# A decoder trunk on eight cores: normalisation, transposes and values later in the engines' lists

### What is the reference?

```python
h = x @ w_in + b_in
q, k, v, g_attn, u_pool, g_pool = jnp.split(h, SPLIT_POINTS, axis=-1)
a = banded_sink_attention(q, k, v, sinks, bias_hqk, valid) * silu(g_attn)   # window 128, 16 heads of 64
b = multiscale_pool(u_pool, w_pool, pool_scale) * silu(g_pool)             # windows 2, 4, 8, 16
mix = concat([a, b]) @ w_out
ple = sigmoid(x @ w_gate_ple) * (p_i @ w_ple)
x = layer_norm(DEEPNORM_ALPHA * x + mix + ple, ln_gain, ln_bias)
```

### What was edited?

Four keys become constants. The normalisation moves from 0.55 to 1.2 slots behind the scores, the transposes from 0.9 to 1.9 (their copy stays 0.12 behind), the values from 1.6 to 2.7 (AB stays 0.12 behind), and the wished place of the attention gates from 5.6 j + 3.2 to 5.6 j + 4.4. Instructions, buffers and waits are the same; only their order in the lists changes.

```diff
--- before.py
+++ after.py
@@ -33,6 +33,8 @@
 
 FIRST = 4
 NEG = -1.0e30
+NORM, TRANSPOSE, VALUES = 1.2, 1.9, 2.7
+GATE = 4.4
 
 PASSES = ((0, 1, 4), (0, 5, 4), (0, 9, 3), (1, 2, 5), (1, 7, 5), (2, 3, 4), (2, 7, 5), (3, 4, 3), (3, 7, 5))
 
@@ -90,7 +92,7 @@
         for j in range(8):
             if j:
                 want.append((5.6 * j - 0.9, "Q", j))
-            want.append((5.6 * j + 3.2, "GA", j))
+            want.append((5.6 * j + GATE, "GA", j))
         for g in range(4):
             want += [(11.5 * g + 3.2, "U", 2 * g), (11.5 * g + 5.2, "U", 2 * g + 1)]
             want += [(11.5 * g + 9.4, "GP", 2 * g), (11.5 * g + 11.4, "GP", 2 * g + 1)]
@@ -152,12 +154,12 @@
                 tensor.append((t, "S", p, j, i))
                 vector.append((t + 0.12, "score", p, j, i))
                 scalar.append((t + 0.3, "exp", p, j, i))
-                vector.append((t + 0.55, "norm", p, j, i))
-                tensor.append((t + 0.9, "T", p, j, i))
-                scalar.append((t + 1.02, "turn", p, j, i))
-                tensor.append((t + 1.6, "PV", p, j, i))
+                vector.append((t + NORM, "norm", p, j, i))
+                tensor.append((t + TRANSPOSE, "T", p, j, i))
+                scalar.append((t + TRANSPOSE + 0.12, "turn", p, j, i))
+                tensor.append((t + VALUES, "PV", p, j, i))
                 if i + 1 == P.group_of(i)[1]:
-                    vector.append((t + 1.72, "AB", p, j, P.groups.index(P.group_of(i))))
+                    vector.append((t + VALUES + 0.12, "AB", p, j, P.groups.index(P.group_of(i))))
         if not P.ends_layer:
             pool.append((t0 + 50.0, "carry", p))
         if P.heads_layer:
```

### What does the profiler show before the change?

One profiled execution on the slowest core, in us unless ns is written; L12 is line 12 of the kernel. 1 busy time (PEld: TensorE's weight loads), 2 busy tenths in 40 slices (PEclk: granted clock), 3 DMA queues, 4 the chain that ended last, 5 costly groups with the idle time before them and its releaser, 6 DMA issues.

```text
span 3084.1 us, 55195 instructions; the slowest of 8 cores (3062.8 to 3084.1 us)
## 1 busy us (share of the span) xinstructions
PE 2631.9 (85%) x17908; PEld 1437.2 (47%) x17908; DVE 1845.8 (60%) x3630; ACT 1190.7 (39%) x2533; POOL 447.8 (15%) x891
## 2 busy tenths in 40 slices
PE   5888888887779998989899888999889677899993
PEld 3433444344445555555555444455555444455551
DVE  2555566555555666466665667566655655566657
ACT  1433245414433544135541454245541444144422
POOL 1111111111111111111111111111111111111110
PEclk9999999999999999999999999999999989999996
DMA  8997878797787665655657677766557677977662
GB/s 132 166 163 140 144 128 156 125 155 127 136 136 135 107 103 102 115 100 102 106 96 127 103 117 125 132 112 113 100 96 121 115 125 127 152 121 118 116 112 89
DMA packets 157043, 377.36 MB, mean 122 GB/s; under 512 B 19808, under 2 KB 74592, under 8 KB 156768
## 3 DMA queue, kind: packets, MB, share of 16 engines
q0 software_dynamic: 124368, 334.48, 66.8%
q1 hardware_dynamic: 32400, 39.35, 4.2%
HBM read 699.81 MB, written 8.39 MB: 230 GB/s over the span
## 4 chain that ended last, share of the span: by engine, by line
PE 52%; DVE 22%; issue 12%; ACT 7%; DMA 5%; DVEq 1%; POOL 1%; ACTq 0%; SPq 0%; POOLq 0%
PE psum L485 42%; ACT sc L566 5%; DVE sc L748 4%; DVE nm L754 3%; DMA ws<-wO 3%; PE psum L360 3%; DVE sc L764 2%; DMA bt<-bias 2%; DVE x L842 2%; PE psum L348 2%; PE psum L388 2%; PE psum L455 1%; PE psum L376 1%; DVE uw L675 1%; DVE uw L669 1%
## 5 line engine op out<-in xcount | busy, mean ns | idle before, releaser
L485 PE MATMUL psum<-xb,ws 128*128 128x512 bf16 (+2 forms) x10448 | 1861.0, 324 | 0.0
L485 PEld LDWEIGHTS psum<-xb,ws 128*128 128x128 bf16 x10448 | 888.7, 99 | 687.2 <-issue 51.2
L485 PE MATMUL psum<-ab,ws 128*128 128x512 bf16 (+2 forms) x3328 | 545.8, 326 | 39.1 <-DMA ws<-wO 37.9
L566 ACT ACTIVATE sc<-sc,nm 128x257 bf16<-128x257 f32 x608 | 305.6, 505 | 609.2 <-DVE nm L754 608.2
L485 PEld LDWEIGHTS psum<-ab,ws 128*128 128x128 bf16 x3328 | 284.0, 99 | 297.7 <-issue 62.6
L360 PE MATMUL psum<-idb,sc 128*128 128x128 bf16 x1216 | 120.7, 223 | 286.9 <-DVE sc L764 252.8
L856 POOL DMA_DIRECT2D ws<-wA x305 | 161.5, 529 | 1268.5 <-PE psum L485 941.0
L748 DVE TENSOR_TENSOR sc<-psum,bt 128x512 f32<-128x512 f32 x304 | 208.7, 687 | 132.9 <-PE psum L348 132.3
L573 ACT ACTIVATE pt<-psum 128x512 bf16<-128x512 bf16 x304 | 180.8, 595 | 252.2 <-PE psum L360 251.5
L580 ACT ACTIVATE tt<-x 128x640 f32<-128x640 f32 (+2 forms) x135 | 88.3, 654 | 460.1 <-DVE x L779 460.1
L360 PEld LDWEIGHTS psum<-idb,sc 128*128 128x128 bf16 x1216 | 76.7, 98 | 379.7 <-issue 369.8
(11 more groups left out here) (93 smaller groups left out, 2223.2 us busy)
## 6 DMA issues: line engine op xcount, KB each, us to landing
ws<-wA POOLq DMA_DIRECT2D x306, 512.0 KB, 6.2
ws<-wG POOLq DMA_DIRECT2D x144, 512.0 KB, 6.1
ws<-wO POOLq DMA_DIRECT2D x144, 512.0 KB, 6.9
bt<-bias SPq DMA_DIRECT2D x72, 256.0 KB, 5.6
we<-wE POOLq DMA_DIRECT2D x144, 64.0 KB, 5.8
x<-xT SPq DMA_DIRECT2D x32, 256.0 KB, 9.0
outT<-x SPq DMA_DIRECT2D x16, 320.0 KB, 2.2
wp<-wP POOLq DMA_DIRECT2D x36, 128.0 KB, 6.2
```

The lines of the kernel that those rows point to most:

```text
L485: mm = pe.matmul(PS(base + lo, base + hi), lhsT=W[:, dc, :], rhs=src[:, lo:hi], start=(m == 0), stop=(m == DC - 1))
L566: act.activation(out=s.bitcast(BF16)[:, 0:257], in_=s[:, 0:257], func=AF.Exp, bias=NM[:, b, h:h + 1], accum_out=DEN[:, b, h:h + 1]).then_i ...
```

### How fast was the old version?

| | |
|---|---|
| median of 3 runs | 3090.37 us (3083.96 to 3091.17) |
| the profiled execution, its own time | 3085.63 us |
| its span, first to last instruction of the slowest core | 3084.1 us |
| spans of the eight cores | 3062.8 to 3084.1 us |
| mean granted clock of the eight cores | 0.959 to 0.965 |

### What did the forecast say?

Bound: the tensor engine's 452 us idle, 274 of it transposes waiting, mostly for the normalisation. 274 - 29 - 30 - 23 + 10 = 202 us off 3084 gives span 2882, time 2888 us; own range 2835 to 2920.

### What happened to the run time?

Faster: a run takes 6.3% less time than it did.

The changed kernel takes 2895.7 us (median, 2888.6 to 2896.4) against 3089.7: a ratio of 0.937, 95% interval 0.935 to 0.939. Times here are of executions in which neither die ran at a lower granted clock than the other, except for the last kernels (from "One more half slot" on), whose chip gave none, so that they and the kernels beside them are compared by the slowest core of its undisturbed die. The forecast was 2888, its own range 2835 to 2920. The time fits; several terms of the sum do not, and the rest of this document is about them.

The account below looks back on a forecast made before the run.

Parts of the forecast that it names:

- T's waits gone: Transposes of a block's probabilities, one slot later: of 274 us of waits, 29 stay at pass starts and 30 elsewhere.
- PV's waits: Values matmuls behind their copy on the scalar engine: cover 1.3 us (four blocks) or 4.1 (five), cost put at nothing.
- more waits for weights: Weight loads late as the tensor engine speeds up: 13 us in pass 0, 5 in each three-block pass, 23 us lost.
- clock and busy time: Shorter waits lower the tensor engine's clock less often: 43 us of clock, halved twice, 10 us back; bounds 0 and 21.
- Pass starts: First transposes of eight passes, behind the layer-norm chain: 46 us of waits, of which 29 stay.
- The normalisation's place: Normalisation 0.65 slots later on the vector engine costs about 1.3, 1.8, 2.2 us; transposes gain 2.0, 2.5, 3.1 net.
- L376 stays without waits: Sign that the forecast is right: the values matmuls (PV) still never wait.
- the rival: Values wait behind the next block's exponentials in four- and five-block passes; decides from 0.8 us a block; 3272 us, chance 0.05.
- the rival's 188 us: Three-block attention stage at the output stage's pace, 50 x 3.75 us; in the rival of 2942 us, chance 0.18.
- A clock that falls with density: Rival: the clock falls as the tensor engine gets denser; change lost under 0.89, 3372 us at 0.81; chance 0.03.
- Nothing comes of it: Rival: the vector engine is the limit, transposes wait as long at their new place; 3090 us, chance 0.06.
- weights take most of it back: Rival: weight loads limit three-block attention stages to 206 us and pass 0 gains nothing; gain 148, 2942 us; chance 0.18.

Follow-up runs that it names:

- One more half slot: Transposes at 2.4 and values at 3.2 slots instead of 1.9 and 2.7, against the changed kernel: 2917.9 us against 2888.1.

### Why was the prediction right, and where it was not?

The main mechanism was right: T was late by the chain on DVE and ACT, and one slot more covers most of it. The forecast span was 2882, the measured one 2894.8. But that the sum came so near is in good part luck, as errors of up to 54 us in its terms had opposite signs. From 202 us forecast to 189 measured (by the table above; T's 285.7 there holds 12 us put down to other releasers than the 274):

| term | forecast | measured | effect on the gain |
|---|---|---|---|
| T's waits gone | 274 - 29 - 30 = 215 | 237 | +22 |
| PV's waits | 0 | 34.7 | -35 |
| new waits at S, E, M and chunks | 0 | 53.9 | -54 |
| more waits for weights | 23 | 1.3 | +22 |
| clock and busy time | 10 | 42.6 | +33 |
| all else | 0 | 1.0 | -1 |

**T.** T's waits fell to 48.8 us where I left 59, and by line to 23.0 for L766 where I said under 80. Pass starts kept 13.8 us at T and 11.6 at S, 25.4 together, against 29 forecast for T alone: the size held, the place only half. The 21.1 us that the earlier trace rows put down to ACT L539, and I to a gate, were waits for the normalisation too: in the 9.21 us one, L764 ended at 2407.02 and L539 merely after it, at 2407.11. I did not see that with one slot the scores of block 1 move ahead of the transposes of block 0 and meet the wait for their bank first.

**The normalisation's place.** I reckoned that it takes 1.3 to 2.2 us of each slot gained and that enough is left. The run with the normalisation put back shows what this costs: 21 us and more. That part of the change works against the rest, as T's waits show, 46.8 us with it and 12.0 without.

**PV, the step that failed most plainly.** "L376 stays without waits" was wrong: 34.7 us. The mechanism stood among the rivals, with its place, and "what lies between on ACT may use it" of the 1.3 us of cover; then I put it at nothing. It should have been a term. Its size is far from the 0.8 us a block from which the rival decides: 26 waits of 1.2 us each for the copy, in 256 blocks. And they lie where the cover was small: 30 of the 34.7 us in the four-block passes, 0.4 in the five-block ones.

**New waits at E, M, S and chunks.** No term of mine had them. They grow with the shift (E: 8.1 before, 15.9 at half of it, 27.1 after, 55.4 at half a slot more). With the gates half-way back E stays (27.8), while S and M fall a little, from 20.1 and 20.4 to 16.3 and 16.9 on the same core. Which of DVE's steps sets each of them was not measured by itself; the cause of this part stays open.

**Weights.** Where I had the chunks' waits for weights grow from 38 us to 50 or 80, they stand at 39.2, 1.3 us more. Halving the bytes gave 8.5 us in the attention stage of pass 0, where I had 13, and nothing in the three-block attention stages, where I had 10; it gave 18.6 us in their output stages, where the rate that I took for the limit was read. The Trainium skill's "Perfetto Trace Analysis", section "Identifying the Most-Contended Engine", by which the engines' occupancy misleads, is borne out in the three-block attention stages, with a share of 0.95 in pass 2 (core 1, all the bytes) and nothing to be had from half the bytes. In the output stage the case does not tell the two ways of judging apart: 170 GB/s written, an estimated 340 read if all of it is float32, is close to the 358 that the Trainium skill's "DMA: Bandwidth & Descriptors" gives in "Bandwidth", and there the stage went from 56 to 48 us when the bytes were halved. The failed step is that I carried a limit from one stage into another with other work, and that I took the waits of the earlier trace rows for transfers, when most were POOL's list. Nor was 3.75 us the time of an output chunk: the 60 us hold seventeen chunks, one of them the next pass's K, five blocks wide; the sixteen O chunks took 53.9 us, 3.4 each, so that the rival's 188 us was too high.

**Clock.** The mean clock came out as forecast (0.97; measured 0.972 to 0.975 over the cores), but its worth did not. A fit over 60 cores of ten kernels puts PE's busy time at 2494 us + 0.145 us for each wait of PE + 0.84 of the clock time lost (span times one less mean clock), with a spread of 2.2 us. From before to after the waits fell from 263 to 181 and the lost time from 117.4 to 76.8 us, means over the cores: by the fit 12 and 34 us, 46 in all, and the mean busy time did fall from 2630.5 to 2584.5. Waits and lost time fall together in these kernels, so the split between them is the fit's and was not tried by itself. I had taken 43 us of clock and halved it twice; the halvings were without ground.

**Stages and the other rivals.** Attention stages of some 185, 225 and 275 us were forecast; measured 184.6 and 201.2, 227.3 to 241.5, 264.4 to 277.7, and 232.4 in pass 0. Output stages kept their times, as said. A clock that falls with density did not come: the busiest output stage ran 70.73 of 71 us at 1.00. "Nothing comes of it" is out by 237 us of T's waits; "weights take most of it back" by the 35 us that half the bytes give in all.

### What carries over to other kernels?

When a stall goes, add up the engine's idle time by step, for all steps, before and after: a good part of it comes back in front of the next steps, and a rival with a place and 1.3 us of cover deserves a term, not a zero. Move the consumer that is late and leave its producer early: here 157 us more of waiting on DVE, which had idle time, cost nothing. Before a wait for a transfer is called bandwidth, read the queue that issues it, for an issue waiting at its head held up all those behind.

### What did the runs show of the hardware?

One DMA issue on POOL waited 13.19 us for PE, and the weight loads behind it went only then; moving that one issue three slots later, once a pass, gave 26 us of 2887. And PE's busy time in the profile is longer where it waits more often, by 0.145 us a wait in the fit above, beside the clock; why was not shown. Halving the bytes of the weight loads shortened a three-block output stage from 56 to 48 us and left the attention stage ahead of it as long as it was, though its DMA share was 0.95.
